# Wider column blocks in the second mixer's input projection, x loaded in quarters, and a row by row finish

## The diff under test

- The second mixer's input projection is cut into seven column blocks instead of nine. Before: three of 256 columns (q, k, v), four of 388 (xbc with dt), two of 512 (z). After: q of 512, kd of 272 (k, v and dt), xb0 to xb2 of 512 (xbc), two of 512 (z). The host puts the dt columns of w_in_2 behind v for this. The order of small steps between the slots, and of ScalarE and VectorE around them, is written anew.
- x is loaded in four quarters of its columns instead of two halves, the last three behind the first three weight slots. In the first layer nT1, nT2 and nT3 are issued on TensorE behind slots 0, 1 and 2 of mla0; before, nT1 was ahead of slot 0 and nT2 and nT3 behind it. The identity matrix is loaded ahead of the first gains, and 11 warming matmuls are issued instead of 16.
- The last feed-forward product finishes row tile by row tile, and the final squares, inverse norm and scaling of row tile 0 come ahead of those of row tile 1.

```diff
--- before
+++ after
...
@@ -157,12 +157,12 @@
+    add("q", "w_in_2", D, 0, 512, 2, KD, "h", 0)
+    add("kd", "w_in_2", D, 512, KVD, 3, KD, "h", 0)
     for i in range(3):
-        add(f"qkv{i}", "w_in_2", D, 256 * i, 256, 4, KD, "h", 0)
-    for i in range(4):
-        add(f"xd{i}", "w_in_2", D, 1792 + 388 * i, 388, 2, KD, "h", 0)
+        add(f"xb{i}", "w_in_2", D, 1808 + 512 * i, 512, 2, KD, "h", 0)
     for i in range(2):
-        add(f"z{i}", "w_in_2", D, 768 + 512 * i, 512, 2, KD, "h", 0)
+        add(f"z{i}", "w_in_2", D, 784 + 512 * i, 512, 2, KD, "h", 0)
     for i in range(2):
@@ -171,9 +171,9 @@
     order = """
-        nT0 nT1 qkv0 nT2 nT3 qkv0 qkv1 qkv1 cvT0 cvT1 qkv2 qkv2 xd0 xd0 qkT0 qkT1 qkT2 qkT3 qkT4 xd0 S0 S1 xd0
-        xd1 xd1 PT0 PT1 S2 S3 xd1 xT0 O0 xd1 xd2 PT2 PT3 S4 S5 xd2 O2 xT1 xT2 xd2 xd2 PT4 PT5 xd3 xd3 O4 pad0
-        xT3 xd3 xd3 z0 xT4 xT5 z0 z0 z0 cs xsT0 xsT2 xsT1 xsT3 cr0 cr1 z1 cb0 cb1
+        nT0 nT1 q nT2 nT3 q q q kd cvT0 cvT1 kd kd xb0 xb0 qkT0 qkT1 qkT2 qkT3 qkT4 xb0 S0 S1 xb0 xb1 xb1
+        PT0 PT1 S2 S3 xb1 O0 xT0 xT1 xb1 xb2 PT2 PT3 S4 S5 xb2 O2 xT2 xT3 xb2 xb2 PT4 PT5 z0 O4 pad0 xT4 xT5
+        z0 z0 z0 cs xsT0 xsT2 xsT1 xsT3 cr0 cr1 z1 cb0 cb1
         z1 y0 cr2 cr3 z1 y1 z1 y2 cr4 cr5 wo0 y3 wo0 y4 cr6 cr7 wo1 y5 wo1 ssT0 ssT1 y6 y7 wo0 wo0 wo1
...
@@ -280,7 +279,7 @@
      ("pb0", 0): "hgT1", **{("wo0", i): f"yT{i}" for i in range(4)}},
-    {("wo0", 0): "O4", ("wo0", 2): "ssT1",
+    {**{("q", i): f"nT{i}" for i in range(4)}, ("wo0", 0): "O4", ("wo0", 2): "ssT1",
      ("wo0", 4): "ssT3"},
...
@@ -460,9 +459,9 @@
         def _(sp):
-            def x_half(half):
-                cols = slice(half * 512, half * 512 + 512)
-                sp.dma_start(x[:, :, cols], A["x"][:, cols].rearrange("(t p) d -> p t d", p=P)).then_inc(x_in[half], 16)
+            def x_quarter(i):
+                cols = slice(i * 256, i * 256 + 256)
+                sp.dma_start(x[:, :, cols], A["x"][:, cols].rearrange("(t p) d -> p t d", p=P)).then_inc(x_in[i], 16)
@@ -532,8 +531,8 @@
                     sp.dma_start(dst, src.rearrange("(k p) n -> p k n", p=P)).then_inc(landed[g % RING], 16)
-                    if g == 0:
-                        x_half(1)
+                    if g < 3:
+                        x_quarter(g + 1)
                 s = o.ffn0
...
@@ -573,7 +572,7 @@
             pe.wait_ge(zeroed, 1)
-            for _ in range(16):
+            for _ in range(11):
                 pe.matmul(misc[2][:, 0:P], warm, warm, start=True, stop=True)
@@ -631,14 +630,7 @@
-                if name == "qkv0" and i == 0:
-                    sweep(cells[0:4], (0,))
-                    shared(layer, "nT2")
-                    shared(layer, "nT3")
-                    mm = sweep(cells[4:8], (1,))
-                elif name == "qkv0":
-                    mm = sweep(cells, (2, 3))
-                elif (name, i) in LAST_SLOTS:
+                if (name, i) in LAST_SLOTS:
                     sweep(cells[0::2], ())
@@ -718,7 +710,7 @@
                     if layer == LAYERS[0] and kind == "nT":
-                        pe.wait_ge(x_in[i // 2], 16)
+                        pe.wait_ge(x_in[i], 16)
                         if i == 3:
@@ -836,7 +828,7 @@
                 elif kind == "xT":
-                    pe.wait_ge(*AC.at(layer, f"xd{(0, 1, 1, 2, 3, 3)[i]}.t1"))
+                    pe.wait_ge(*AC.at(layer, f"xb{i // 2}.t1"))
                     transposes(layer, name, [xd[:, t, k * P:(k + 1) * P] for k in (2 * i, 2 * i + 1)
@@ -963,6 +955,17 @@
+                def last_rows(g):
+
+                    for t in range(NT):
+                        down_sweep(g, 10, down_cells(g, 10, (0,), (t,)), t == 0)
+                        down_sweep(g + 1, 10, down_cells(g + 1, 10, (0,), (t,))).then_inc(*PE.mark(f"x_half{t}"))
+                        mm = down_sweep(g, 10, down_cells(g, 10, (1,), (t,)))
+                        if t:
+                            mm.then_inc(*PE.slot("used", g))
+                        mm = down_sweep(g + 1, 10, down_cells(g + 1, 10, (1,), (t,)))
+                        mm.then_inc(*(PE.slot("used", g + 1) if t else PE.mark("x_row0")))
+
                 def last_down(g):
@@ -992,7 +995,10 @@
                 down(g + 4, FSTEPS - 2, between=FSTEPS - 1)
-                last_down(g + 6)
+                if layer == LAYERS[-1]:
+                    last_rows(g + 6)
+                else:
+                    last_down(g + 6)
@@ -1000,7 +1006,9 @@
                         run_slot(layer, item[1], item[2])
-                    elif item[1] in ("nT2", "nT3") and layer[0] == 1:
+                        if layer == LAYERS[0] and item[1] == "mla0" and item[2] < 3:
+                            shared(layer, f"nT{item[2] + 1}")
+                    elif item[1] in ("nT1", "nT2", "nT3") and layer == LAYERS[0]:
                         continue
...
@@ -1260,19 +1268,18 @@
                 paired = zqkv[:, :, 0:HB * DB].rearrange("p t (h g d) -> p t h g d", h=HB // 2, g=2)
-                for i in range(2):
-                    banks = wait_product(layer, f"qkv{i}")
-                    for t in range(NT):
-                        act.activation(paired[:, t, :, i, :], banks[t][:, 0:256].rearrange("p (h d) -> p h d", h=4),
-                                       ACT.Copy, scale=inv(layer, "x", t)).then_inc(*AC.mark(f"qkv{i}.t{t}"))
-                copy_product(layer, "qkv2", lambda t: zqkv[:, t, 512:768], rms="x")
+                banks = wait_product(layer, "q")
+                for t in range(NT):
+                    act.activation(paired[:, t, :, :, :], banks[t][:, :].rearrange("p (g h d) -> p h g d", g=2, h=HB // 2),
+                                   ACT.Copy, scale=inv(layer, "x", t)).then_inc(*AC.mark(f"q.t{t}"))
+                copy_product(layer, "kd", lambda t: zqkv[:, t, 512:512 + KVD], rms="x")
                 for i in range(5):
                     b = wait_bank(layer, f"qkT{i}")
                     act.activation(qkT[1][:, i, :], b[:, 0:T], ACT.Copy).then_inc(*AC.mark(f"qkT{i}"))
                 def mixed(i):
-                    copy_product(layer, f"xd{i}", lambda t: xd[:, t, 388 * i:388 * i + 388], rms="x")
+                    copy_product(layer, f"xb{i}", lambda t: xd[:, t, 512 * i:512 * i + 512], rms="x")
@@ -1335,20 +1342,19 @@
                 channels(0)
+                channels(1)
                 mixed(1)
                 turned_weights(layer, 2)
                 turned_weights(layer, 3)
                 softmax(layer, 4)
                 softmax(layer, 5)
                 weighed(layer, 2)
-                channels(1)
                 channels(2)
+                channels(3)
+                mixed(2)
                 turned_weights(layer, 4)
                 turned_weights(layer, 5)
-                mixed(2)
                 weighed(layer, 4)
-                channels(3)
-                mixed(3)
                 act.wait_ge(*DV_.at(layer, "dt_u"))
@@ -1392,8 +1398,8 @@
+            act.dma_start(ident, A["const"][:, C_ID:C_ID + P]).then_inc(ident_in, 16)
             act.dma_start(first[0:8, :], A["norm_mix"][0:1, :].rearrange("a (k p) -> (a k) p", p=P)).then_inc(mix_in, 16)
-            act.dma_start(ident, A["const"][:, C_ID:C_ID + P]).then_inc(ident_in, 16)
             act.dma_start(first[8:16, :], A["norm_ffn"][0:1, :].rearrange("a (k p) -> (a k) p", p=P)).then_inc(lb_in, 16)
@@ -1407,18 +1413,25 @@
                     body((block, l))
-            for half in range(2):
-                for t in range(NT):
-                    v = slice(half * 512, half * 512 + 512)
-                    c = 2 * t + half
-                    act.wait_ge(*DV_.at(LAYERS[-1], f"x_ffn{2 * half + t}"))
-                    act.activation(xdump[:, t, v], x[:, t, v], ACT.Square, scale=D ** -0.5,
-                                   accum_out=small[:, c:c + 1]).then_inc(fin_ms, 1)
-            for t in range(NT):
+            def final_square(t, half):
+                v = slice(half * 512, half * 512 + 512)
+                c = 2 * t + half
+                act.wait_ge(*DV_.at(LAYERS[-1], f"x_ffn{2 * half + t}"))
+                act.activation(xdump[:, t, v], x[:, t, v], ACT.Square, scale=D ** -0.5,
+                               accum_out=small[:, c:c + 1]).then_inc(fin_ms, 1)
+
+            def final_row(t):
                 act.wait_ge(fin_r, t + 1)
                 act.wait_ge(fin_gain, t + 1)
                 act.activation(hrow[:, t, 0:512], hrow[:, t, 0:512], ACT.Copy, scale=small[:, RS + t:RS + t + 1])\
                     .then_inc(fin_rows[t], 1)
+
+            final_square(0, 0)
+            final_square(0, 1)
+            final_square(1, 0)
+            final_row(0)
+            final_square(1, 1)
+            final_row(1)
...
@@ -1619,6 +1639,17 @@
+                if layer == LAYERS[-1]:
+                    dve.wait_ge(*PE.at(layer, "x_half0"))
+                    residual(layer, [(0, 0, acc[0])], ["x_ffn0"])
```

(55 more changed lines are left out.)

## The program it belongs to

```python
def hybrid_mixer(h, w_in, conv_w, conv_b, dt_bias, a_log, d_skip, ssm_norm, w_out, cos, sin):
    proj = h @ w_in                                  # 1024 x 3344
    q, k, v, z, xbc, dt = jnp.split(proj, [Q_END, K_END, V_END, Z_END, XBC_END], axis=-1)
    # widths: q 512, k 128, v 128, z 1024, xbc 1536, dt 16
    q = partial_rotary(q.reshape(...), cos, sin)
    k = partial_rotary(k.reshape(...), cos, sin)
    attn = dilated_attention(q, k, v)
    xbc = jax.nn.silu(causal_depthwise_conv(xbc, conv_w, conv_b))
    xs, bm, cm = jnp.split(xbc, ...)
    dt = jax.nn.softplus(dt + dt_bias)
    y = ssd_chunked(xs, dt, -jnp.exp(a_log), bm, cm) + d_skip[:, None] * xs
    y = rmsnorm(y * jax.nn.silu(z), ssm_norm)
    return jnp.concatenate([attn, y], axis=-1) @ w_out

def second_block(x, ...):
    h = x
    for layer in range(DEPTH):
        h = h + hybrid_mixer(rmsnorm(h, norm_mix[layer]), w_in[layer], ...)
        h = h + swiglu(rmsnorm(h, norm_ffn[layer]), w_gate[layer], w_up[layer], w_down[layer])
    return rmsnorm(h, final_norm)
```

## Baseline

| | |
|---|---|
| median of three runs | 1432.07 us (1431.99 to 1432.17) |
| profiled execution, its own time | 1432.51 us |
| its span | 1430.7 us |
| TensorE matmul busy | 1421.5 us (99%), 7938 matmuls |
| VectorE busy | 927.7 us (65%) |
| ScalarE busy | 804.5 us (56%) |
| granted TensorE clock, mean | 0.998 |
| chain that ended last | TensorE 99% |
| idle time of TensorE put down to a wait | 2.2 us: 1.0 for arena, 1.0 for w_hi, 0.2 for w_lo |
| warming matmuls (L577), start and busy | 1.05 us, 6.28 us |
| last record of TensorE ends, last product | 1423.84 us |

### Profiler output for the unedited kernel

How to read it: one execution, slowest core, us unless ns; L and a number is a source line. 1 busy time by engine, 2 the same in 40 slices (tenths; PEclk the granted TensorE clock), 3 DMA queues, 4 the chain that set the end, 5 groups by cost and what they waited for, 6 DMA issues and landing times.

```text
span 1430.7 us, 20211 instructions
## 1 busy us (share of the span) xinstructions
PE 1421.5 (99%) x7938; PEld 1201.8 (84%) x7938; DVE 927.7 (65%) x1288; ACT 804.5 (56%) x1311; POOL 80.5 (6%) x86
## 2 busy tenths in 40 slices
PE   9999999999999999999999999999999999999998
PEld 8887888888888878888889988888888988888886
DVE  5698765565467988555556788655555788655553
ACT  6775555444467654544445788544445688544443
POOL 0122200000002220000000000000000000000001
PEclk9999999999999999999999999999999999999999
DMA  8653456666365445576564435566554544566661
GB/s 284 213 161 119 156 164 204 197 191 191 108 224 177 148 137 167 158 221 194 186 187 144 128 119 162 177 209 206 190 183 120 156 148 142 180 193 192 191 188 49
DMA packets 178702, 245.47 MB, mean 172 GB/s; under 512 B 18976, under 2 KB 130224, under 8 KB 178608
## 3 DMA queue, kind: packets, MB, share of 16 engines
q1 hardware_dynamic: 178416, 244.11, 54.7%
q10 hardware_dynamic: 192, 0.08, 0.0%
HBM read 243.10 MB, written 1.05 MB: 171 GB/s over the span
## 4 chain that ended last, share of the span: by engine, by line
PE 99%; DVE 0%; ACT 0%; issue 0%; DVEq 0%; ACTq 0%
PE acc L566 19%; PE acc L569 19%; PE acc L572 19%; PE misc L566 10%; PE misc L569 10%; PE misc L572 10%; PE misc L667 3%; PE misc L933 1%; PE misc L734 1%; PE misc L709 1%; PE misc L675 1%; PE misc L886 0%; PE misc L887 0%; PE misc L884 0%; PE misc L688 0%; PE misc L577 0%
## 5 line engine op out<-in xcount | busy, mean ns | idle before, releaser
L1434 DVE TENSOR_TENSOR w_lo<-w_raw,w_hi 128x1024 fp32r<-128x1024 f32 (+3 forms) x472 | 555.0, 1192 | 267.9 <-ACT w_hi L1024 266.3
L1024 ACT ACTIVATE w_hi<-w_raw 128x1024 fp32r<-128x1024 f32 (+3 forms) x472 | 478.9, 1031 | 271.6 <-PE misc L572 164.4
L566 PE MATMUL acc<-w_hi,h_hi 128*128 128x512 f32 (+3 forms) x832 | 208.8, 373 | 1.0 <-ACT w_hi L1024 1.0
L569 PE MATMUL acc<-w_lo,h_hi 128*128 128x512 f32 (+3 forms) x832 | 201.1, 364 | 0.2 <-DVE w_lo L1434 0.2
L572 PE MATMUL acc<-w_hi,h_lo 128*128 128x512 f32 (+3 forms) x832 | 200.9, 364 | 0.0
L566 PE MATMUL misc<-w_hi,h_hi 128*128 128x512 f32 x640 | 175.5, 396 | 0.0
L569 PE MATMUL misc<-w_lo,h_hi 128*128 128x512 f32 x640 | 171.5, 390 | 0.0
L572 PE MATMUL misc<-w_hi,h_lo 128*128 128x512 f32 x640 | 171.5, 390 | 0.0
L569 PEld LDWEIGHTS acc<-w_lo,h_hi 128*128 128x128 f32 x832 | 147.9, 188 | 22.9 <-DVE w_lo L1434 0.7
L572 PEld LDWEIGHTS acc<-w_hi,h_lo 128*128 128x128 f32 x832 | 148.0, 188 | 21.8
L566 PEld LDWEIGHTS acc<-w_hi,h_hi 128*128 128x128 f32 x832 | 142.2, 188 | 22.5 <-ACT w_hi L1024 2.5
(11 more groups left out here) (229 smaller groups left out, 1182.5 us busy)
## 6 DMA issues: line engine op xcount, KB each, us to landing
w_raw<-in_w_in SPq DMA_DIRECT2D x92, 512.0 KB, 4.3
w_raw<-in_w_gate SPq DMA_DIRECT2D x176, 256.0 KB, 2.9
w_raw<-in_w_up SPq DMA_DIRECT2D x176, 256.0 KB, 3.1
w_raw<-in_w_down SPq DMA_DIRECT2D x88, 512.0 KB, 3.4
w_raw<-in_w_out SPq DMA_DIRECT2D x40, 512.0 KB, 3.8
w_raw<-in_w_in SPq DMA_DIRECT2D x32, 388.0 KB, 3.5
w_raw<-in_w_in SPq DMA_DIRECT2D x16, 336.0 KB, 4.5
w_raw<-in_w_proj_a SPq DMA_DIRECT2D x8, 512.0 KB, 4.2
```

The source lines that it names most:

```text
L566: pe.matmul(dst, st[0][:, k, t * P:(t + 1) * P], rhs, start=first, stop=False)
L569: pe.matmul(dst, st[0][:, k, t * P:(t + 1) * P], rhs, start=False, stop=False)
L1024: act.activation(w_hi[:, g % RING, 0:w], w_raw[:, g % RING, 0:w], ACT.Copy)\
L1434: dve.tensor_tensor(w_lo[:, g % RING, 0:w], w_raw[:, g % RING, 0:w], w_hi[:, g % RING, 0:w].bitcast(F32), ALU.subtract)\
```

## Measured

Change in run time: +0.73%.

The changed kernel takes 1443.24 us (median of six executions, 1440.28 to 1443.85) against 1432.12 us (1431.99 to 1432.88) of the kernel before on the same occasion: ratio 1.0073, 95% interval 1.0062 to 1.0084, about 11 us slower. The forecast was 1435.1 us, slower by 3. The six executions of the changed kernel lie 3.6 us apart, those of the kernel before 0.9: the fastest (1440.28) had a mean granted clock of 0.996, the slowest (1443.85) one of 0.993.

A forecast was written before the change was run, and what follows sets the result against it. TensorE was taken to bound the kernel nearly everywhere. Terms -3.1 - 0.7 + 7.4 - 1.2 + 0.3 = +2.7 us, plus some 0.3 for new waits, gave 1435.1 us, range 1431.4 to 1437.6.

The forecast's parts named there:

- TensorE bounds the kernel, so a wait added there is lost whole: Nearly everywhere: TensorE holds 99% of the chain, so matmul time removed is gained whole and added waits are lost whole.
- Each of slots 1 to 3 repeats the dependent run: First layer's start: transposes 0.44 plus 4.15 us, thrice 4.6 = 13.8 us instead of 6.4, so 7.4 us lost.
- The gaps priced at full clock: First layer's start: the 7.4 us loss counted repeated dependent runs, with no term for a lower TensorE clock.
- The first operand comes 1.2 us earlier: Start: fewer warming matmuls, an earlier identity and a smaller first piece of x bring the first h_hi forward about 1.2 us.
- Squares and later splits cost 0.3 us: Start: squares and later splits come late behind nT3 and cost about 0.3 us.
- The wider column blocks save 3.1 us in two layers, with 0.3 for new waits: Second mixer: matmuls fall from 51.3 to 49.7 us per layer, 3.1 us less in all; new waits cost some 0.3.
- The finish saves 0.7 us, the last row's chain staying as long: Kernel's end: row 0's store goes out earlier, 0.7 us less behind the last scaling; the last row's chain is unchanged.
- The forecast's strongest way to a faster kernel: Start: operand 2 us or more earlier, dependent runs overlap, start costs 2 us; near 1430.3 us, no chance of its own.

## Afterwards

### Why the prediction was wrong

**The cause of the slowdown.** In the first layer each of the operand groups nT1, nT2 and nT3 was put behind the weight slot before it, so TensorE had to wait until ScalarE and VectorE had taken and split the operands and then the slot, again for every slot, and the clock granted to it fell in these waits. With only that order undone the kernel took 1430.76 us instead of 1443.24: it costs 12.5 us, more than the whole slowdown of 11.1. The forecast had the direction and this reason right; it had 3.0 us.

**TensorE bounds the kernel, so a wait added there is lost whole: right.** The first 512-wide block began 11.26 us later than before, and the last matmul of the kernel still 11.11 us later. Nothing in 1,400 us took the delay back.

**Each of slots 1 to 3 repeats the dependent run, 4.6 us instead of 2.1: right in mechanism and size, at full clock.** The run is: operands split, then the slot split, then multiplied. The forecast read 4.15 us for it from the first h_hi to the end of slot 0, added 0.44 for transposes and took it three times. With short matmuls of no use put into the gaps, which kept the clock up, slots followed each other after 4.62, 5.27 and 4.53 us, together 14.4 against the 13.8 forecast. The 5.27 holds 0.9 us of waiting for w_lo: five small steps of VectorE, begun from 13.30 to 13.95 us, stood ahead of that split, which the forecast did not count. With slots 1 to 3 split ahead of the operands instead of behind them, the last two distances were 3.5 us and the kernel took 1437.09: the place of the splits was part of the wait, as the forecast said.

**The gaps priced at full clock: the step that failed most.** The forecast counted waiting, and matmuls at their usual speed; it put the clock at nothing without a reason. The new waits, none over 1.65 us, let the granted clock fall: 0.50 (1.2 GHz) from 17 to 19 and from 23 to 29 us, 0.57 from 9 to 13, where it had been 1.00 throughout. Twelve short warming matmuls put into the gaps kept it at 1.00 and gave back 3.8 us (1439.47 us; 4.0 at the start of the first 512-wide block) without taking a single dependence away. So about 4 of the 11 us are slower matmuls.

**The first operand comes 1.2 us earlier: right in direction, the size partly luck.** The first h_hi began at 6.90 us instead of 8.18, which is 1.28. But the four profiles with the new loads have it at 6.67 to 7.09, and the old start, which gave 8.18 in the kernel before, gave 7.33 in both kernels that had only the new mixer. With the new loads and the old order the first 512-wide block began at 24.68 us, against 26.22 in the profile of the kernel before and 25.36 with the new mixer alone. By the latter the gain is 0.7 us.

**Squares and later splits cost 0.3 us: about right.** With the gaps filled TensorE waited 0.31 us for the split behind slot 3, and the next slot began 0.46 us later than it could have, where the kernel before lost nothing.

**The wider column blocks save 3.1 us in two layers, with 0.3 for new waits: the matmul time was right, the waits were too small, the second step that failed.** In the kernel before these blocks took 51.3 us per layer; afterwards 192 matmuls, one each 0.2268 us, and 48, one each 0.1255, make 49.6, so 1.7 less. From the layer's first slot to its output projection, though, 98.21 us became 98.14. TensorE now waits 0.8 us for ScalarE at the last attention weighing and 0.5 us for VectorE behind the cumulative sums. The whole delay is more, counted from where TensorE could have begun by the spacing of the matmuls ahead. The weighing began at 846.63 and could have at 845.66 (844.75 and four of 0.227): 0.97, before 0.09. The transposes began at 860.06 and could have at 859.30 (857.99 and twelve of 0.109): 0.76. Together 1.64 us are new. With the new mixer alone the kernel took 1431.99 us beside 1432.56, ratio 0.9997 (0.9987 to 1.0007). The forecast's 0.3 us stood for both layers together, the runs show 3.3. When ScalarE served the last weights first, the 0.8 us went and the 0.5 became 1.0, so half came back (97.75 us).

**The finish saves 0.7 us, the last row's chain staying as long: right behind the last scaling, wrong ahead of it.** From the end of the last matmul to the end of the last scaling 3.14 us became 3.34, and from there to the end of the span 3.72 became 3.11. Together 6.86 became 6.45, and 6.35 in the kernel with the old operand order: a gain of 0.4 to 0.5.

**The sum.** Forecast +3.0 us of span. Missed: 4.0 for the clock, 2.9 less from the mixers (forecast 3.1, measured about 0.2) against the 0.3 allowed for it, 0.3 at the finish, and 0.7 to 0.8 in the start beyond the clock (7.24 later with the gaps filled, forecast 6.5), most of it the wait for w_lo. 3.0 + 4.0 + 2.6 + 0.3 + 0.75 = 10.65, and the spans differ by 10.7. The sum fits these profiles better than its terms are known: the start of the first 512-wide block alone differed by 0.86 us between two profiles with the same code ahead of it.

**The other side.** The forecast's strongest way to a faster kernel was that the dependent runs overlap. They did not while each operand stood behind a slot; with the old order the rest of the change does come out 0.14% faster (ratio 0.9986, 0.9977 to 0.9996). That its 1430.76 us lies near the 1430.3 of this rival is luck, as the repeated runs were taken out of it, not overlapped, and the wider blocks gained next to nothing. Beside the new mixer alone (1431.99 us on the same chip) the new loads and the new finish together are worth 1.2 us.

### What to carry to other kernels

Issue the transposes that feed a split operand at least one slot ahead of their use; in a kernel that is bound by TensorE, one ordered behind the slot costs the whole chain through two other engines, each time. Price such a gap twice, once as waiting and once as slower matmuls after it, and put short matmuls of no use into the gap to tell the two apart. Fewer matmuls in a stage are worth only what the slowest other engine's chain in that stage leaves: read its order of work there before counting the saving.

### What the runs showed of the hardware

- Waits of 0.2 to 1.65 us between short bursts at the start were enough to bring the granted clock to 0.50; the kernel before had waits of 1.0 and 0.2 us in the same place and stayed at 1.00, and so did the one with the gaps filled (waits of up to 0.98 us). With the splits ahead of the operands it read 0.50 after waits of 1.65 and 0.23 us, and 1.00 again from 14 us on, between waits of 0.79 to 1.02. Whether the length of a wait decides, or how many follow each other, these runs don't show.
- The 32 records of the 16 warming matmuls (two for each) took 6.28 us in one profiled execution of the kernel before and 5.42 in the kernel with the new mixer alone, whose start is the same code. TensorE began 7 records a microsecond in both; it went faster between 4 and 5 us in the latter and only between 6 and 7 us in the former, though the granted clock reads 1.00 from the beginning. As the first useful work stands behind them, the start of the first 512-wide block moved by 0.86 us (25.36 against 26.22) without any change of the code. A gain of under a microsecond at the start can't be read from one pair of profiles.
